# Eleven batches with one unit moved into the opening, both index scores in one stretch, and the first unit's first part split by halves

## The edit

There are 11 batches instead of 14: for query tile 0 the two groups of a kind are one batch of eight heads of 128 keys, in one probability slot of 1024 columns. The value products run after chunks 2, 4, 7 and 10, up to three groups in a stretch, and the last group no longer stands between the projections; it writes columns of its own. Both index scores run after each other, in two pairs of PSUM banks. The split of unit 13 and one top-k round come earlier. At the start of the program the first part of unit 0 is rounded and split in two halves of 512 columns, its second part ahead of the second half of the lift, and TensorE waits for each piece by itself.

```diff
-def _nsa(qt):
-    return [("sel", qt, 0), ("sel", qt, 1), ("win", qt, 0), ("win", qt, 1), ("cmp", qt, 0)]
-
-BATCHES = _nsa(0) + _nsa(1) + [("dsa", qt, g) for qt in range(2) for g in range(2)]
+BATCHES = [
+    ("sel", 0, 0), ("win", 0, 0), ("cmp", 0, 0),
+    ("sel", 1, 0), ("sel", 1, 1), ("win", 1, 0), ("win", 1, 1), ("cmp", 1, 0),
+    ("dsa", 0, 0), ("dsa", 1, 0), ("dsa", 1, 1)]
...
-VALUE_GROUPS = [(0, 1), (2, 3), (4,), (5, 6), (7, 8), (9,), (10, 11), (12, 13)]
-VALUES_AT = {1: 0, 3: 1, 4: 2, 6: 3, 8: 4, 9: 5, 11: 6}
+VALUE_GROUPS = [(0,), (1,), (2,), (3, 4), (5, 6), (7,), (8,), (9, 10)]
+VALUES_AT = {2: (0, 1, 2), 4: (3,), 7: (4, 5), 10: (6, 7)}
...
 NG = len(VALUE_GROUPS)
-SLOT_FREE = {5: 1, 7: 2, 10: 4, 12: 5}
+SLOT = {0: 0, 1: 1, 3: 2, 4: 3, 5: 0, 6: 1, 8: 2, 9: 0, 10: 1}
+SLOT_FREE = {5: 1, 6: 2, 8: 4, 9: 5}
...
 def heads_of(b):
-    return 8 if BATCHES[b][0] == "cmp" else 4
+    kind, qt, _ = BATCHES[b]
+    return 4 if kind != "cmp" and qt else 8
...
-
-def slot_of(b):
-
-    kind, qt, g = BATCHES[b]
-    pair = next(n for n, group in enumerate(x for x in VALUE_GROUPS if len(x) == 2) if b in group)
-    return 2 * (pair % 2) + g
...
         ACC = [[SC[0], SC[1]], [O[0], O[1]]]
+        INDEX = [O, SC]
...
         blank_done = sem("blank_done")
+        first_hi_done = sem("first_hi_done")
+        first_lo_done = sem("first_lo_done")
...
-        strip_sums = TO[:, :, 0:P].rearrange("p a (k i) -> p a k i", k=4)
+        def strip_sums(col):
+            return TO[:, :, col : col + P].rearrange("p a (k i) -> p a k i", k=4)
...
                     act.wait_ge(first_part_in, 16)
-                    round_part(0, 0)
-                    lift(l, 0, 0, [1])
+                    act.activation(whi[0][:, 0:512], raw[0][:, 0:512], ACT.Copy).then_inc(first_hi_done, 1)
+                    act.activation(whi[0][:, 512:PART], raw[0][:, 512:PART], ACT.Copy).then_inc(hi_done, 1)
...
                     round_part(0, 1)
+                    lift(l, 0, 0, [1])
...
                         ins = act.activation(
-                            rl[:, :, half, :], SC[half][:, 0 : 2 * n].rearrange("p (a n) -> p a n", a=2),
+                            rl[:, :, half, :], INDEX[qt][half][:, 0 : 2 * n].rearrange("p (a n) -> p a n", a=2),
...
                     else:
-                        w, p = n, probs[:, slot_of(b), :]
+                        w, p = n, probs[:, SLOT[b], :]
...
                     act.wait_ge(values_done, l * NG + GROUP_END[branch, tok])
-                    act.activation(by_strips(dst, ks, tok), strip_sums, ACT.Copy).then_inc(t_hi_done, 1)
+                    col = P if (branch, tok) == ("dsa", 1) else 0
+                    act.activation(by_strips(dst, ks, tok), strip_sums(col), ACT.Copy).then_inc(t_hi_done, 1)
...
                     kcT[:, 0:N_CMP], turn_bank("cmpo")[:, 0:N_CMP], ACT.Copy, scale=0.5).then_inc(kc_done, 1)
+                split(l, at, 13)
...
                     c, tok = Z_CHUNKS + k // 2, k % 2
-                    split(l, at, 2 * c + 1 + tok)
+                    if k:
+                        split(l, at, 2 * c + 1 + tok)
...
                             )
-                    if k in (5, 10):
-                        split_o("nsa", k // 10, ychi, 0)
+                    if k in (3, 8):
+                        split_o("nsa", k // 8, ychi, 0)
...
                 split_o("dsa", 0, xhi, 4)
+                split_o("dsa", 1, xhi, 4)
...
                 split(l, at, 27)
-                split_o("dsa", 1, xhi, 4)
...
                     lift_first(l, 0, range(4))
+                    dve.wait_ge(first_hi_done, 1)
+                    dve.tensor_tensor(
+                        wlo[0][:, 0:512], raw[0][:, 0:512], whi[0][:, 0:512].bitcast(F32), ALU.subtract
+                    ).then_inc(first_lo_done, 1)
                     dve.wait_ge(hi_done, part_value(0, 0))
-                    subtract_hi(0, 0)
-                    lift_first(l, 0, range(4, KT))
+                    dve.tensor_tensor(
+                        wlo[0][:, 512:PART], raw[0][:, 512:PART], whi[0][:, 512:PART].bitcast(F32), ALU.subtract
+                    ).then_inc(lo_done, 1)
...
                     subtract_hi(0, 1)
+                    lift_first(l, 0, range(4, KT))
...
                             then(dve.tensor_tensor(f, f, gate, ALU.mult))
-                    own = cmp_probs if kind == "cmp" else probs[:, slot_of(b), :]
+                    own = cmp_probs if kind == "cmp" else probs[:, SLOT[b], :]
...
-                def split_o(n_hi, tok, dst_hi, dst_lo, ks):
+                def split_o(n_hi, tok, dst_hi, dst_lo, ks, col=0):
...
                     dve.tensor_tensor(
-                        by_strips(dst_lo, ks, tok), strip_sums, by_strips(dst_hi, ks, tok).bitcast(F32), ALU.subtract
+                        by_strips(dst_lo, ks, tok), strip_sums(col), by_strips(dst_hi, ks, tok).bitcast(F32), ALU.subtract
...
                 dve.tensor_tensor(hid_t, hid_t, hid_v, ALU.mult).then_inc(gelu_inner, 1)
+                topk_round()
...
                 mask_and_max(1)
+                split(l, at, 13)
...
                     c, tok = Z_CHUNKS + k // 2, k % 2
-                    weigh(k + 1)
-                    if k in (6, 8):
+                    if k + 1 < NB:
+                        weigh(k + 1)
+                    if k == 6:
                         topk_round()
-                    if k == 8:
+                    if k == 6:
...
                         mask_and_max(k + LEAD)
-                    split(l, at, 2 * c + 1 + tok)
-                    if k in (5, 10):
-                        split_o(3 + k // 10, k // 10, ychi, yclo, 0)
+                    if k:
+                        split(l, at, 2 * c + 1 + tok)
+                    if k in (3, 8):
+                        split_o(3 + k // 8, k // 8, ychi, yclo, 0)
                 gated(0, 1, 0, 0)
-                split_o(5, 0, xhi, xlo, 4)
                 gated(0, 1, 0, 1)
-                weigh(13)
+
+                split_o(6, 0, xhi, xlo, 4)
+                split_o(6, 1, xhi, xlo, 4, P)
...
                 gated(1, 2, 0, 1)
-                split_o(6, 1, xhi, xlo, 4)
...
+                        very_first = l == 0 and occ == 0 and peeled and tok == 0 and a == 0
...
                             wait_lifted(l, which, tok, kt)
+                            if very_first and kt == 0:
+                                pe.wait_ge(first_lo_done, 1)
+                            elif very_first and kt < 3:
+                                pe.wait_ge(lo_done, part_value(0, kt - 1))
...
                             G[tok], tok, xhi, xlo, 4 * a, (slot + a) % RING, 512, a == 0, a == 1,
-                            unit=None if tok else unit, before=lifted if peeled else None)
+                            unit=None if tok or very_first else unit, before=lifted if peeled else None)
...
-                def scores(si, qT, kT_, pairs, qt, n):
-
-                    if si:
+                def scores(si, banks, qT, kT_, pairs, qt, n):
+
+                    if si > 1:
...
                             ins = pe.matmul(
-                                SC[half][:, j * n : (j + 1) * n], qT[rows, pr, qt * P : (qt + 1) * P], kT_[rows, 0:n],
+                                banks[half][:, j * n : (j + 1) * n], qT[rows, pr, qt * P : (qt + 1) * P], kT_[rows, 0:n],
...
                     keys = {"sel": kswT[:, 0, :], "win": kswT[:, 1, :], "cmp": kcT, "dsa": kdT}[kind]
-                    pairs = range(4) if kind == "cmp" else range(2 * g, 2 * g + 2)
-                    scores(b + 2, qT, keys, pairs, qt, keys_of(b))
+                    pairs = range(4) if heads_of(b) == 8 else range(2 * g, 2 * g + 2)
+                    scores(b + 2, SC, qT, keys, pairs, qt, keys_of(b))
...
                         pe.wait_ge(dsa_v_in, (l + 1) * 16 * 16)
-                    opens = {0: 0, 3: 1, 6: 2, 7: 3}
-                    if opens.get(n):
-                        pe.wait_ge(o_drained, l * 4 + opens[n])
+                    opens = (0, 3, 6, 7)
+                    if n in (3, 6):
+                        pe.wait_ge(o_drained, l * 4 + n // 3)
+                    col = P if n == 7 else 0
...
                                     }[kind]
-                                    slot, w = slot_of(group[0]), P * (qt + 1)
-                                    p = probs[rows, slot : slot + 2, 0 : 4 * w].rearrange(
-                                        "p g (h e k) -> p g h e k", h=2, e=2)[:, :, :, grp, STRIP * kk : STRIP * (kk + 1)]
+                                    slot, keys = SLOT[group[0]], slice(STRIP * kk, STRIP * (kk + 1))
+                                    if qt:
+                                        p = probs[rows, slot : slot + 2, :].rearrange(
+                                            "p g (h e k) -> p g h e k", h=2, e=2)[:, :, :, grp, keys]
+                                    else:
```

(14 more changed lines are left out.)

## The program it belongs to

```python
# NSA: three softmaxes (compressed blocks, selected blocks, window), gated and added
o = gb[..., 0:1] * o_c + gb[..., 1:2] * o_s + gb[..., 2:3] * o_w
# DSA: an index score picks the 64 keys of each query
score = jnp.einsum('bqhs,bqh->bqs', jax.nn.relu(logits), iwb)
score = jnp.where(key_pos[None, None, :] <= t[None, :, None], score, NEG)
_, sel = lax.top_k(score, top_k)
s = jnp.einsum('bqhd,bqkd->bhqk', qb, kg)
p = masked_softmax(s, (sel <= t[None, :, None])[:, None])
# merge, and the way back to the residual
merged = g_a * (y_a @ proj_a[l]) + g_b * (y_b @ proj_b[l]) + g_c * (y_c @ proj_c[l])
x = x + merged @ w_out[l]
```

## Where the time went without the edit

| | |
|---|---|
| time, median of 3 (lowest to highest) | 1194.32 us (1194.15 to 1194.35) |
| the profiled execution: its time, its span | 1194.0 us, 1192.2 us |
| TensorE busy, granted clock | 1177.6 us (99%), 0.998 |
| VectorE busy | 979.5 us (82%) |
| ScalarE busy | 618.5 us (52%) |
| DMA | 223.53 MB, 187 GB/s |

### One profiled run, no edit

How to read it: one execution, slowest core, us unless ns; L and a number is a source line. 1 busy time by engine, 2 the same in 40 slices (tenths; PEclk the granted TensorE clock), 3 DMA queues, 4 the chain that set the end, 5 groups by cost and what they waited for, 6 DMA issues and landing times.

```text
span 1192.2 us, 18931 instructions
## 1 busy us (share of the span) xinstructions
PE 1177.6 (99%) x6442; PEld 965.8 (81%) x6442; DVE 979.5 (82%) x2136; ACT 618.5 (52%) x1044; POOL 72.3 (6%) x151
## 2 busy tenths in 40 slices
PE   7999999999999999999999999999999999999997
PEld 6888888887778888888888888888877788888886
DVE  7988887676979698888788898775779796988886
ACT  6544446646664454544464444465666645444443
POOL 5300000420000000000000000024000000000000
PEclk9999999999999999999999999999999999999999
DMA  9655554552545455455565555545444354655554
GB/s 378 227 197 178 187 204 148 201 186 92 177 142 184 170 205 201 175 208 181 206 224 200 207 181 210 190 145 195 151 151 143 142 212 145 229 192 205 206 179 143
DMA packets 37143, 223.53 MB, mean 187 GB/s; under 512 B 6752, under 2 KB 9440, under 8 KB 11232
## 3 DMA queue, kind: packets, MB, share of 16 engines
q1 hardware_dynamic: 35360, 216.36, 50.9%
q10 hardware_dynamic: 1696, 6.43, 1.6%
q0 software_dynamic: 32, 0.00, 0.0%
HBM read 218.58 MB, written 1.05 MB: 184 GB/s over the span
## 4 chain that ended last, share of the span: by engine, by line
PE 89%; DVE 8%; issue 2%; ACT 1%; DMA 0%; DVEq 0%; ACTq 0%
PE G L1407 22%; PE G L1408 21%; PE G L1409 21%; DVE wlo L956 4%; PE TO L1409 3%; PE TO L1407 3%; PE TO L1408 3%; PE SC L1407 3%; PE SC L1409 3%; PE SC L1408 3%; PE SC L1627 2%; PE TO L1674 1%; PE TO L1423 1%; PE TO L1617 1%; DVE gates L1231 1%
## 5 line engine op out<-in xcount | busy, mean ns | idle before, releaser
L956 DVE TENSOR_TENSOR wlo<-raw,whi 128x1024 fp32r<-128x1024 f32 x396 | 469.1, 1226 | 99.3 <-ACT whi L581 97.4
L581 ACT ACTIVATE whi<-raw 128x1024 fp32r<-128x1024 f32 x396 | 397.4, 1053 | 254.8 <-PE G L1409 137.0
L1407 PE MATMUL G<-whi,xhi 128*128 128x512 f32 x1184 | 463.9, 392 | 3.2 <-DVE wlo L956 2.2
L1408 PE MATMUL G<-wlo,xhi 128*128 128x512 f32 x1184 | 457.5, 386 | 0.0
L1409 PE MATMUL G<-whi,xlo 128*128 128x512 f32 x1184 | 457.4, 386 | 0.0
L1407 PEld LDWEIGHTS G<-whi,xhi 128*128 128x128 f32 x1184 | 222.3, 188 | 56.0 <-DVE wlo L956 4.4
L1409 PEld LDWEIGHTS G<-whi,xlo 128*128 128x128 f32 x1184 | 222.4, 188 | 45.6
L1408 PEld LDWEIGHTS G<-wlo,xhi 128*128 128x128 f32 x1184 | 222.5, 188 | 42.7
L1044 DVE STREAM_TRANSPOSE shared_q<-shared_q 32x128 f32<-32x128 f32 x640 | 193.6, 303 | 8.3
L652 ACT ACTIVATE shared_q<-G,stat 128x256 f32<-128x256 f32 x88 | 41.8, 475 | 78.0 <-PE G L1409 75.4
L766 ACT ACTIVATE probs<-sm,stat 128x128 f32<-128x128 f32 (+1 forms) x96 | 42.6, 445 | 52.2 <-DVE stat L1184 52.2
(11 more groups left out here) (197 smaller groups left out, 982.0 us busy)
## 6 DMA issues: line engine op xcount, KB each, us to landing
raw<-stream SPq DMA_DIRECT2D x200, 1024.0 KB, 4.7
gates<-w_in ACTq DMA_DIRECT2D x2, 2048.0 KB, 8.8
z<-z SPq DMA_DIRECT2D x32, 64.0 KB, 4.3
x<-x_in SPq DMA_DIRECT2D x4, 256.0 KB, 5.7
raw<-stream SPq DMA_DIRECT2D x2, 512.0 KB, 5.2
small<-small_in ACTq DMA_DIRECT2D x2, 414.5 KB, 3.3
const<-const_in SPq DMA_DIRECT2D x1, 690.0 KB, 11.6
z<-zkv SPq DMA_DIRECT2D x32, 16.0 KB, 2.3
```

The source lines that it names most:

```text
L581: act.activation(whi[s][:, c], raw[s][:, c], ACT.Copy).then_inc(hi_done, 1)
L956: dve.tensor_tensor(wlo[s][:, c], raw[s][:, c], whi[s][:, c].bitcast(F32), ALU.subtract).then_inc(lo_done, 1)
L1407: pe.matmul(o, ahi, bhi, start=first, stop=False)
L1408: pe.matmul(o, ahi, blo, start=False, stop=False)
```

## Timing with the edit

The kernel needs nearly the same time, 0.46% more.

| | before | with the change |
|---|---|---|
| time, median (lowest to highest) | 1194.36 us (1194.15 to 1195.09) | 1200.22 us (1198.51 to 1200.55) |
| ratio to before, 95% interval | | 1.0046 (1.0035 to 1.0057) |
| the profiled execution: its time, its span | 1194.0 us, 1192.2 us | 1198.51 us, 1196.7 us |
| TensorE busy | 1177.6 us (99%) | 1176.2 us (98%) |
| VectorE, ScalarE busy | 979.5, 618.5 us | 975.6, 616.8 us |

The change costs 5.9 us, although TensorE, VectorE and ScalarE all have less to do.

A forecast was written before the change was run, and what follows sets the result against it. The prediction took TensorE to set the end: 2.4 us saved per mixer, 4.8 us in two, and 0.6 us in the opening, so 1194.3 - 4.8 - 0.6 = 1188.9 us, range 1187.0 to 1191.3.

The forecast's parts named there:

- TensorE sets the end: Whole kernel: TensorE's time sets the end, so a gain needs fewer TensorE microseconds or a shorter opening.
- I give back about that much for eight-head masks delaying splits: Each mixer: eight-head masks delay weight splits, costing about the 0.5 us gained on gate sums.
- The 0.5 us on gate sums: Each mixer: TensorE's 0.5 us wait on gate sums should go, since VectorE loses the last batch's weighing there.
- The small products save 2.4 us per mixer: Each mixer: fewer score batches save 0.65 us, joined value groups 0.9, fewer stretches 0.6, joined index scores 0.25.
- 0.6 us in the opening: Opening: splitting 512 columns first starts the first product about 0.5 us earlier; the other token's lift then limits; 0.6 us saved.
- The rival, VectorE falling behind to 1197 us: Four chunks of each mixer: full-width batches put VectorE about 1 us behind, giving 1197 us; slower had chance 0.04.

## Review

### Why the prediction was wrong

The prediction said 1188.9 us; the change took 1200.22 us against 1194.36 us before, slower by 0.46%. The main cause is one unit of weights that comes late in each mixer. TensorE waits 2.44 us for the second half of unit 14, and after some of these waits goes on at half clock for six to eight products. With this one split placed a step earlier on ScalarE and on VectorE, and nothing else altered, the kernel took 1191.86 us, 8.4 us less than with the change, and 0.21% less than before.

- **TensorE sets the end, so that only its time and the opening matter.** True of the kernel before, and not enough. VectorE was busy for 82% of the span and ScalarE for 52%, but such shares don't show that here the two feed each other in a chain, where each stands idle while the other works. With the change, that chain ran from 260 to 288 us of the first mixer without a matmul in it.
- **"I give back about that much for eight-head masks delaying splits": 0.5 us in each mixer.** This is the step that failed. The term was a lump set equal to a gain elsewhere, for masks on VectorE alone, and no chain of steps was followed for it. The cost sits in the two batches ahead of the loop over chunks, which the prediction doesn't mention. They went from four heads to eight. Each then passes through a mask, exponentials, and a weighing with its transpose in turn, with weight splits queued between. The exponentials of batch 0 take 3.2 us where they took 1.6. The lag against the kernel before grew from 1.3 us at the exponentials of batch 0 to 6.9 us at the mask of batch 2; before, unit 14 came some 0.5 us ahead of its need. What it cost was 0.83 us of waiting for VectorE to drain a score bank and 2.44 us for unit 14 in each mixer, and up to 1.5 us for the clock: 3.3 to 4.8 us where I had 0.5. In two mixers that is 6.5 to 9.5 us, set against some 4 us that the small products save; 5.9 us were measured.
- **The 0.5 us on gate sums should go in each mixer.** It shrank to 0.33 us and did not go.
- **The small products save 2.4 us per mixer.** Nearly right, some 2.0 us as far as the waits let it be told. Sixteen score passes took 1.10 us where two stretches of eight took 1.28, the three joined value groups 2.15 instead of 2.52, the two of `dsa` 2.83 instead of 3.08. With unit 14 in time the mixers were 1.1 and 1.2 us shorter than before, with 0.83 us of the score-bank wait still in each; the two add up to the 2.0 us. With VectorE masking one batch before it weighs the other, besides, that wait was gone, but the wait for unit 16 grew by 0.54 us per mixer, and the kernel took 1191.31 us, 0.55 us less. Even so it stayed 2.4 us over the forecast.
- **0.6 us in the opening, then the other token's lift limits.** The first product did start earlier, at 8.87 instead of 9.33 us. But the limit, named without a time, already stood beside it: the first product for the second token started at 16.60 us, before at 16.61 us, and now waited 0.47 us for that token's lift. Unit 1 lands, ScalarE rounds it, takes the two squares, and the lift of the second token follows; that rounding began at 10.73 us, before at 10.33 us. With the opening's edits alone the kernel took 1194.41 us against 1194.48 us; the interval of that ratio, 0.9991 to 1.0009, doesn't rule out 0.6 us, and it is the trace that shows where the gain goes. It isn't the same in every execution: in the profile of the kernel with unit 14 early, with the same opening, the rounding began at 10.24 us and the second token's first product at 16.14 us. In the profile of the opening alone most products of the first unit ran 0.43 us apart, the pace of half clock elsewhere, although the profile lists full clock there, and the second token's first product came at 17.07 us.
- **The rival, VectorE falling behind to 1197 us.** Its time was too low, its sign right. But it isn't VectorE's throughput that fails, as the rival had it: with one split moved on both engines it keeps up, and it has 4 us less to do than before. It is the order of two queues. The Trainium skill says in "Trainium Architecture — The Big Picture", section "Inside one NeuronCore", that each engine has its own instruction stream and meets the others only through semaphores. The traces agree: moved on ScalarE alone the split left a wait of 2.5 us and a time of 1200.23 us; moved on VectorE alone it left 0.80 us there and 2.32 us at unit 16, and 1199.70 us (one execution each).

### What to carry to other kernels

Merging work into wider batches saved the fixed cost of each here, and made every serial hand-over between the engines longer; where a chain of hand-overs runs into a loop, count its length against the time at which the first consumer arrives, not the busy shares. When a feeder is late, look at what stands ahead of it in the queue of every engine that it passes through, and move it on all of them, into time in which they stand idle. A start that comes earlier is worth little until the next thing that the engine waits for comes earlier too.

### What the runs showed of the hardware

After some of its long waits TensorE's clock fell, after none of the short ones. Of the changed kernel, two stretches right behind equal waits of 2.44 us, in the first and in the second mixer of one execution (window; us, then busy us and instructions of TensorE, its weight loads, VectorE, ScalarE and GpSimd, granted clock, DMA share, GB/s):

```profile
288.80:291.80 3.00, 2.99 (x13) 2.18 (x13) 2.90 (x5) 2.85 (x6) 0.00 (x0) 1.00 0.25 49
...
878.20:882.50 4.30, 4.24 (x12) 3.20 (x12) 3.87 (x6) 2.89 (x7) 0.00 (x0) 0.65 0.46 131
```

Over three profiles (the change, and unit 14 moved on either engine alone) with six waits of 2.3 to 2.5 us, the clock fell after four of them, to a mean of 0.62 to 0.65 over such a stretch, which is part at 1.2 and part at 2.4 GHz; after the waits of 0.8 us in the mixers of the same profiles it never did. Products of 512 columns then started 0.43 us apart, and 0.227 us at full clock (21 of them from 258.94 to 263.71 us of the kernel before). Why the clock fell after one of two equal waits and not after the other, no run shows. The Trainium skill, "TensorE: Matmul & The Clock Gate", section "Wait — 56ns, not 53.3ns?", gives 426.7 ns and 215.7 ns for 512 columns at the two levels. The first agrees with the traces; the second is a little less than what they show.

One execution of the changed kernel was 1.7 us quicker than the median (1198.51 against 1200.22 us). It had one such fall, and a mean clock of 0.997; the other five had 0.995, as had the profiled one with two falls and 1200.23 us. That they too had two is likely, and not shown.
